# Loading the third dilated cache: four transfers per tile, one per sequence, in place of two, one per half of the partitions

### What does this kernel compute?

```python
DIL_PATTERNS = ((128, 1), (512, 4), (2048, 16))     # (window, dilation) of the caches 0, 1, 2
...
def layer_a_sample(x, bufs, past_len, norm_g, w_in, q_gain, k_gain, w_out):
    N, T, _ = x.shape                                # 8, 4
    q, k, v, z = project_a(rms_norm(x, norm_g), w_in, q_gain, k_gain, past_len + jnp.arange(T))
    for g, (win, dil) in enumerate(DIL_PATTERNS):
        L = bufs[g].shape[1]                         # 128, 512, 1024 rows; a row is [k, v] x 8 heads x 64
        cat = jnp.concatenate([bufs[g], jnp.stack([k[:, :, g], v[:, :, g]], axis=2)], axis=1)
        idx = L + jnp.arange(T)[:, None] - dil * jnp.arange(win // dil + 1)[None, :]
        idc = jnp.maximum(idx, 0)
        kg = cat[:, :, 0][:, idc]
        vg = cat[:, :, 1][:, idc]
        s = jnp.einsum('nthd,ntkhd->nhtk', q[:, :, g], kg) * SCALE
        o, lse, _ = masked_attend(s, (idx >= 0)[None, None], vg, 'nhtk,ntkhd->nthd')
...
    return x + dilated_output(outs, lses, z, w_out), states
```

### Which lines change?

A tile of the third cache is fetched by four transfers, one per sequence. Each writes all 128 partitions, 2 KB in each: the lower 64 partitions from one residue, the upper 64 from the other. Before, two transfers wrote 64 partitions each, 4 x 2 KB in each. The bytes and their places are the same, and the value of the semaphore that is waited for follows the number of transfers.

```diff
 def cache_landed(engine, S, m):
-    value = sum(32 if cache_group(i)[2] > NT else 16 for i in range(m % SLOTS_A, m + 1, SLOTS_A))
+    value = sum(64 if cache_group(i)[2] > NT else 16 for i in range(m % SLOTS_A, m + 1, SLOTS_A))
     engine.wait_ge(S.lasting_sem(f"sa_ring{m % SLOTS_A}"), value)
...
     else:
         c = c.rearrange("(p c) n e -> p c n e", c=16)
-        for half in range(2):
-            sp.dma_start(slot[64 * half:64 * half + 64], c[:, 2 * half + kk - 1 - NT]).then_inc(sem, 16)
+        first = kk - 1 - NT
+        for n in range(4):
+            sp.dma_start(slot[:, n, :],
+                         c[:, first:first + 3:2, n, :].rearrange("p h e -> h p e")).then_inc(sem, 16)
```

### What does the profiler show before the change?

How to read it: one execution, slowest core, us unless ns; L and a number is a source line. 1 busy time by engine, 2 the same in 40 slices (tenths; PEclk the granted TensorE clock), 3 DMA queues, 4 the chain that set the end, 5 groups by cost and what they waited for, 6 DMA issues and landing times. The chain is left out here.

```text
span 1405.2 us, 20952 instructions
## 1 busy us (share of the span) xinstructions
PE 1224.7 (87%) x7869; PEld 795.3 (57%) x7869; DVE 466.8 (33%) x1201; ACT 388.6 (28%) x941; POOL 304.0 (22%) x432
## 2 busy tenths in 40 slices
PE   3999999998996896999999979999469797976498
PEld 2576575676775733454464555555257585855343
DVE  1333332001556312342220126666223434342310
ACT  4111111111663304121120126666223333232100
POOL 1455554000002001374320015545200000000000
PEclk9999999999999997899989979999779998998799
DMA  6143344341207993023343427765693145432801
GB/s 223 37 173 151 129 151 152 129 181 53 82 5 199 322 304 120 2 93 121 131 150 109 72 74 223 240 227 193 218 303 88 52 145 156 137 104 84 216 20 45
DMA packets 71134, 197.21 MB, mean 140 GB/s; under 512 B 8618, under 2 KB 13530, under 8 KB 68858
## 3 DMA queue, kind: packets, MB, share of 16 engines
q1 hardware_dynamic: 71034, 195.87, 43.2%
HBM read 185.16 MB, written 73.28 MB: 184 GB/s over the span
## 5 line engine op out<-in xcount | busy, mean ns | idle before, releaser
L444 PE MATMUL bank<-la_region,la_hT 128*128 128x512 f32 x640 | 283.2, 599 | 1.7 <-PEq L164 1.7
L444 PEld LDWEIGHTS bank<-la_region,la_hT 128*128 128x128 f32 x640 | 173.1, 275 | 96.2 <-issue 46.7
L1299 PE MATMUL bank<-lb_region,lb_oT 128*128 128x512 f32 (+2 forms) x528 | 211.2, 560 | 2.0 <-PEq L164 1.6
L1299 PEld LDWEIGHTS bank<-lb_region,lb_oT 128*128 128x128 f32 (+1 forms) x528 | 96.1, 198 | 105.8 <-issue 104.7
L1491 PE MATMUL bank<-cs_chunks_turned,lb_region 128*128 128x252 f32 x512 | 126.5, 393 | 4.7 <-ACT cs_hidden L1555 3.9
L1491 PEld LDWEIGHTS bank<-cs_chunks_turned,lb_region 128*128 128x128 f32 x512 | 96.7, 199 | 18.9 <-issue 5.7
L1544 DVE COPY cs_chunks_turned<-bank 64x512 f32<-64x512 f32 x64 | 43.7, 683 | 121.9 <-PE bank L1476 121.8
L1546 ACT ACTIVATE cs_chunks_turned<-bank 64x512 f32<-64x512 f32 x64 | 37.9, 593 | 139.1 <-PE bank L1476 139.0
L492 POOL TENSOR_TENSOR pa_swapped<-pa_normed,pa_tables 128x256 f32<-128x256 f32 (+1 forms) x60 | 50.2, 855 | 77.3 <-DVE pa_normed L511 77.3
L1872 POOL TENSOR_SCALAR ab_probs<-ab_probs,ab_rec,lb_gates 128x128 f32<-128x128 f32 (+3 forms) x96 | 58.1, 619 | 33.9 <-DVE ab_rec L1918 33.7
L1587 POOL TENSOR_SCALAR cs_ms<-cs_ss 63x4 f32<-63x4 f32 x8 | 1.5, 187 | 278.7 <-DVE cs_ss L1598 278.7
(11 more groups left out here) (334 smaller groups left out, 1814.1 us busy)
## 6 DMA issues: line engine op xcount, KB each, us to landing
la_region<-in_a_w_in SPq DMA_DIRECT2D x10, 2048.0 KB, 8.0
sb_sel_pages<-in_cache_nsa_paged SPq DMA_DIRECT2D x64, 256.0 KB, 4.6
out_new_dil_s<-in_cache_dil SPq DMA_DIRECT2D x8, 2032.0 KB, 12.6
lb_region<-in_b_w_in SPq DMA_DIRECT2D x7, 2048.0 KB, 7.8
la_region<-in_cache_dil SPq DMA_DIRECT2D x13, 1024.0 KB, 16.4
lb_region<-in_cache_nsa_paged SPq DMA_DIRECT2D x32, 256.0 KB, 6.5
sb_cmp_pages<-in_cache_nsa_paged SPq DMA_DIRECT2D x32, 256.0 KB, 3.8
sb_win_rows<-in_cache_nsa_win SPq DMA_DIRECT2D x8, 1024.0 KB, 8.3
```

What stands on the lines that cost most here:

```text
L444: ins = nc.tensor.matmul(U[u.v % 3][:, :], permuted(hT[:, k, :], u.g, u.t), W[:, u.c % 2, k, :], start=(k == 0), stop=(k == KC - 1))
L1299: ins = nc.tensor.matmul(U[u.v % 3][0:u.R, 0:n], hT[:, k, u.t * P:u.t * P + u.R], W[:, u.c % 2, k, 0:n], start=(k == 0), stop=(k == KC - 1))
```

### How long did it take before?

| what | number |
|---|---|
| time, median of 3 runs | 1407.66 us (1402.65 to 1413.33) |
| profiled execution, its own time | 1407.01 us |
| its span in the profile | 1405.2 us |
| TensorE matmuls busy, whole span | 1224.7 us, 87% |
| VectorE, ScalarE, GpSimd busy | 33%, 28%, 22% |
| granted TensorE clock, mean | 0.939 |
| sample attention of layer a: first key tile turned, last output matmul ends | 430.56 us, 542.92 us |
| its loads (425 to 545 us) | 28.81 MB in 14000 packets |

### What was expected?

The prediction took TensorE to set the end of layer a's sample-attention stage, with the loads all landed by 530 us. The sum, 1407.7 - 1.2 with at most 1.5 more, gave about 1406 us, between 1400 and 1414.

### Did it help?

The edit cost 8.7% of the run time.

| | before | after |
|---|---|---|
| time, median of 4 runs | 1409.51 us (1402.65 to 1413.33) | 1531.72 us (1531.04 to 1534.23) |
| ratio after / before, 95% interval | | 1.087 [1.0846, 1.0894] |
| span of the profiled execution | 1405.2 us | 1529.9 us |
| sample attention of layer a, first key tile to last output matmul | 430.56 to 542.92: 112.4 us | 428.61 to 669.83: 241.2 us |
| TensorE matmuls busy, whole span | 1224.7 us | 1243.5 us |

The kernel became 8.7% slower. All of the loss is in the stage of the change, which takes 128.9 us more; the rest of the span is 4 us shorter.

The account below looks back on a forecast made before the run.

Parts of the forecast that it names:

- a pair of tiles in 5.5 us: Layer a's sample attention: about 2.1 MB per third-cache pair at 381 GB/s takes 5.5 us instead of 10, four times.
- The rival: Third-cache loads: two interleaved source row sets move at half the old rate, about 1422 us; slower by over 1%: 0.09.
- More issues cost nothing: Third-cache issues: doubling them costs nothing while the issuing engine waits for full queues; four old ones took 8.74 us.
- Writing 64 partitions did cost rate: Third-cache loads, 470 to 480 us: transfers writing only 64 partitions seem to get about half the rate, 210 against 381 GB/s.
- little of that lay on the path: Sample attention of layer a: of some 18 us of DMA time saved, little lies on the path; TensorE sets the end.
- 1.2 to 2.7 us forecast for the change: Sample attention of layer a: gain of 1.2 us from a TensorE wait, at most 1.5 more from an issue gap.
- TensorE's 1.18 us wait for a tile of the third cache: First half of layer a's sample attention: TensorE's one third-cache wait, 1.18 us before 483.89 us, counted as 1.2 gained.

### Why was the prediction wrong?

**The main cause.** A tile of the third cache holds 64 rows of each of two residues (a residue is a set of every 16th row). The change wrote the source of each transfer with the two residues as the first dimension and their 64 rows as the second, and such a transfer is carried out by two of the 16 DMA engines. Its tiles move at 50 GB/s with a DMA share of 0.13 (2/16), where the kernel before moved them at 210 GB/s (470 to 480 us) to 257 GB/s (495 to 505 us) on all 16. With the 64 rows put first and the two residues second (the rows then go to alternating partitions, and the mask follows), and nothing about number, size or bytes of the transfers changed, the kernel took 1403.56 us in place of 1531.72; the kernel before took 1407.49 beside it. The share and the rate follow the first dimension (the versions with 4 and 8 move as many bytes but read other rows of the cache, so they do not compute the reference):

| first dimension of the source | DMA share | GB/s | TensorE's wait for third-cache tiles | time |
|---|---|---|---|---|
| 2 (the change) | 0.13 | 50 | 112.8 us | 1531.72 us |
| 4 | 0.26 | 100 | 36.3 us | 1450.82 us |
| 8 | 0.52 | 198 | 9.2 us | 1416.34 us |
| 64 (rows first) | 1.05 | 386 | none | 1403.56 us |

The packets in the traces show the engines at work. While these tiles are loaded, two packets are on their way at any moment with a first dimension of 2, four with 4, eight with 8 and 16 with 64, or one or two more, and in all four a packet of 2 KB takes 85 to 88 ns (median). So an engine handles a packet equally fast in all four; only the number of engines differs.

The small packets count the same thing. The two old transfers and the four new ones per tile make 16 and 32 transfers in all; the packets under 512 B fell by 192, from 8618 to 8426, which is 16 x 16 less 32 x 2: one such packet per transfer and engine. The Trainium skill's page "DMA: Bandwidth & Descriptors", section "Why a DMA increments its semaphore by 16 and not by 1", says that the engine count is the largest number up to 16 that divides the slowest dimension (of those larger than 1) on both sides. By that rule a first dimension of 2 against 128 partitions gives 2 engines, and this case's shares of 0.13, 0.26, 0.52 and 1.05 for 2, 4, 8 and 64 agree.

**The step that failed: a pair of tiles in 5.5 us.** The prediction expected two tiles of the third cache, 2.1 MB, to take 5.5 us. It took the rate of a transfer from its destination alone: all 128 partitions, hence 381 GB/s. It looked at where the bytes go and how long each piece is (2 KB on either side), and not at the shape in which the source hands them out. The eight issues of such a pair took 42.69 us, about 21 us for a tile of 1.05 MB (50 GB/s) in place of about 2.8.

**The rival had the place right and the size wrong.** The prediction named the two interleaved row sets, spread badly over the engines, as the strongest way to lose time, at half the old rate, 1422 us, and gave 0.09 to a loss of over 1%. The rate was a quarter of the old 210 GB/s, not half. Eight tiles at 21 us are 168 us of loading in a stage that had lasted 112 us, so the loads became the limit for the whole stage, and no lead of the ring of eight buffers could hide them: TensorE waited for each of the eight, 112.8 us in all. The diff shows the 2 at the front; a price per engine could have been read from the profile before (381 GB/s over 16 engines is 24 GB/s each, so 48 for two), close to the measured 50.

**"More issues cost nothing" was right about the number and wrong about the kind.** The prediction said that twice as many transfers cost nothing. Eight 64-partition transfers per tile, twice as many again, gave 1401.59 us. But a transfer that runs on two engines held SyncE for 5.15 us (median), against 0.61 us with the rows first, so the loads behind it, which can use all engines, were asked for late while 14 engines stood idle.

**What the prediction did not count: the clock.** TensorE's granted clock fell to 0.59 in the stretch from 460 to 480 us, in which it was busy for 2.99 of 20 us, and a tile turned right after a pause took 3.67 us in place of 1.97: nearly the lower of its two levels, 1.2 in place of 2.4 GHz. In the stage its matmuls were busy for 117.4 us in place of 97.3. These 20.1 us and 108.8 us more of idle time (the eight waits, 111.6 us longer than before, less some shorter gaps) make up the 128.9 us by which the stage grew.

**What was right.** Writing 64 partitions did cost rate, at the worst nearly half: with the rows first and all 128 partitions written, the stretch at 210 GB/s became one at 386, and a 2 KB packet there took 88 ns in place of 161. And little of that lay on the path: that version is 0.3% faster than the kernel before (ratio 0.9968, 0.9951 to 0.9986), its stage is 2.4 us shorter (109.9 in place of 112.4), against 1.2 to 2.7 us forecast for the change. TensorE's 1.18 us wait for a tile of the third cache is gone there.

### What carries over to other kernels?

Before a DMA is reshaped, look at the first dimension on both sides, as the program hands it over, and count the engines from it; a rearrangement on the DRAM side that brings a short dimension to the front cost 8.7% here, though all 128 partitions were written. A DMA share that sits at a plain fraction (2/16, 4/16, 8/16) while transfers are waited for points to this fault; reordering the source is then the experiment that shows it. Where the order of rows within a tile is free, as it is for attention keys with a mask that can follow, choose the order that puts the long dimension first.

### What did the runs show that was not expected?

Small transfers to the lower and upper 64 partitions in turn (eight per tile, 128 KB each) moved 262 GB/s from 492 to 500 us, and the larger halves of the kernel before (512 KB each) 257 GB/s from 495 to 505 us but only 220 from 472 to 480 us. A 2 KB packet took 131 ns in the first of these stretches and 133 in the second, against 161 ns from 470 to 480 us. No run here separates what lifts the rate above 210. The kernel with the small transfers is 0.5% faster than the kernel before (ratio 0.9936 to 0.9968), no less than the version that moves 386 GB/s, whose interval (0.9951 to 0.9986) overlaps; where its gain comes from stays open.

For the 64-partition transfers the Trainium skill's page "SBUF — State Buffer", section "Door 1: The DMA port swizzle", says that 64 partitions reach only half of the memory's DMA ports. The 210 GB/s with half of the partitions and 386 GB/s with all of them, both at a share of 1.05 or more, agree with it; the 257 and 262 GB/s are more than half, and no run here shows whether lower and upper halves were under way together in them.
